# Attention 0 spread over tiles 3 to 6, SiLU in tile 7, and attentions 1 and 3 begun earlier

**Profiler page.** The page is one execution under the profiler, slowest core; times in us unless marked ns, Lnnn a source line. Parts: engine busy times, 40 slices in busy tenths (PEclk is TensorE's granted clock), DMA queues, the critical chain, the costliest instruction groups (busy, mean ns, idle before and its releaser), DMA issues.

```text
span 2934.2 us, 46921 instructions; the slowest of 8 cores (2914.9 to 2934.2 us)
## 1 busy us (share of the span) xinstructions
PE 2773.7 (95%) x12760; PEld 1265.7 (43%) x12760; DVE 1477.4 (50%) x2413; ACT 1782.2 (61%) x2950; POOL 337.4 (11%) x489
## 2 busy tenths in 40 slices
PE   7899999999999997988989999999999999999997
PEld 3344444444444443433434444444444444444443
DVE  4345656565556657567557625425325325414442
ACT  2235767576666756458568575674784885886321
POOL 1101213030302031042032000000000000000000
PEclk9999999999999999999999999999999999999998
DMA  9996667576666765765755745446346246325674
GB/s 172 206 275 177 193 177 201 156 227 176 205 194 177 203 178 158 211 191 162 230 150 158 226 118 179 148 126 205 102 128 206 83 116 185 104 78 145 196 213 143
DMA packets 181287, 504.52 MB, mean 172 GB/s; under 512 B 24268, under 2 KB 24460, under 8 KB 179448
## 3 DMA queue, kind: packets, MB, share of 16 engines
q1 hardware_dynamic: 153840, 399.62, 44.8%
q0 software_dynamic: 26624, 100.85, 15.3%
q10 hardware_dynamic: 576, 1.05, 0.1%
HBM read 450.33 MB, written 112.72 MB: 192 GB/s over the span
## 4 chain that ended last, share of the span: by engine, by line
PE 73%; DMA 7%; DVE 6%; ACT 6%; issue 6%; POOL 1%; ACTq 0%; DVEq 0%; SPq 0%; POOLq 0%
PE ps L1239 27%; PE ps L1254 18%; PE ps L1210 8%; PE ps L1219 7%; PE ps L1264 6%; PE ps L1337 4%; DMA AR<-gu 2%; DMA AR<-dn 2%; PE ps L1180 1%; PE ps L1312 1%; DMA AR<-h 1%; ACT AR L1540 1%; DVE AR L1702 1%; ACT AR L1421 1%; ACT L1540 1%
## 5 line engine op out<-in xcount | busy, mean ns | idle before, releaser
L1239 PE MATMUL ps<-AR 128*128 128x512 bf16 x5632 | 1365.3, 381 | 47.9 <-DVE AR L1903 16.5
L1239 PEld LDWEIGHTS ps<-AR 128*128 128x128 bf16 x5632 | 547.6, 98 | 696.1 <-issue 88.6
L1421 ACT ACTIVATE AR<-ps 128x512 bf16<-128x512 f32 (+3 forms) x1152 | 623.4, 565 | 182.1 <-PE ps L1210 147.0
L1254 PE MATMUL ps<-AR 128*128 128x512 bf16 x2816 | 710.4, 383 | 12.2 <-DMA AR<-dn1b 5.7
L1210 PE MATMUL ps<-AR 96*128 96x512 bf16 (+4 forms) x1152 | 421.9, 366 | 48.5 <-ACT AR L1421 29.9
L1219 PE MATMUL ps<-AR 128*96 128x512 bf16 (+6 forms) x1152 | 419.9, 364 | 2.3 <-DVE AR L1865 2.0
L1254 PEld LDWEIGHTS ps<-AR 128*128 128x128 bf16 x2816 | 275.4, 98 | 333.2 <-issue 29.6
L1903 DVE SCALAR_TENSOR_TENSOR AR<-AR,ps 128x512 f32<-128x512 f32 x198 | 135.9, 686 | 388.9 <-ACT AR L1542 388.0
L1376 ACT ACTIVATE AR<-ps 128x512 f32<-128x512 f32 x192 | 113.8, 593 | 227.1 <-PE ps L1254 117.4
L1542 ACT ACTIVATE AR<-ps 128x512 f32<-128x512 f32 x198 | 117.9, 596 | 195.1 <-PE ps L1239 186.9
L1899 DVE TENSOR_TENSOR AR<-AR,ps 128x512 bf16<-128x512 f32 x154 | 105.4, 686 | 258.2 <-ACT AR L1540 147.4
(11 more groups left out here) (150 smaller groups left out, 2248.1 us busy)
## 6 DMA issues: line engine op xcount, KB each, us to landing
AR<-gu2b SPq DMA_DIRECT2D x176, 512.0 KB, 4.1
AR<-gu1b SPq DMA_DIRECT2D x132, 512.0 KB, 4.5
AR<-dn2b SPq DMA_DIRECT2D x128, 352.0 KB, 3.1
AR<-dn1b SPq DMA_DIRECT2D x112, 352.0 KB, 3.9
h<-AR SPq DMA_DIRECT2D x128, 256.0 KB, 4.6
AR<-h SPq DMA_DIRECT2D x128, 256.0 KB, 4.5
AR<-xT SPq DMA_DIRECT2D x116, 256.0 KB, 5.9
AR<-woutb SPq DMA_DIRECT2D x32, 512.0 KB, 4.1
```

What stands on the lines that cost most here:

```text
L1239: ins = e.matmul(ps, lhsT=Wv[:, o:o + 128], rhs=XN[kc], start=kc == 0, stop=kc == 7)
L1254: ins = e.matmul(ps, lhsT=Wv[:, o:o + 128], rhs=HID[j], start=j == 0, stop=j == 21)
L1421: e.activation(out=pt(a, t)[:, qlo:T], in_=ps[:, qlo:T], func=AF.Exp, scale=SCALE).then_inc(s_p, 1)
```

**Old kernel.**

| what | value |
|---|---|
| median of three runs | 2940.94 us |
| the profiled execution: its own time; span of the core shown | 2935.76 us; 2934.2 us |
| spans of the eight cores | 2914.9 to 2934.2 us |
| TensorE (PE) busy | 2773.7 us (95%) |
| ScalarE (ACT) busy | 1782.2 us (61%) |
| VectorE (DVE) busy | 1477.4 us (50%) |
| GpSimd (POOL) busy | 337.4 us (11%) |
| share of TensorE in the chain that ended last | 73% |

**Reference program.**

```python
D_MODEL = 1024; BATCH = 8; SEQ = 4096; D_FF = 2816; LRU_WIDTH = 512
MLA_HEADS = 8; QK_NOPE_DIM = 64; QK_ROPE_DIM = 32; V_HEAD_DIM = 64; CHUNK = 64

def swiglu(x, w_gate, w_up, w_down):
    return (jax.nn.silu(x @ w_gate) * (x @ w_up)) @ w_down

def layer(h):
    h = h + 0.5 * rms_norm(swiglu(rms_norm(h, g1), ...), g2)          # first FFN
    h = h + rms_norm(hybrid_mixer(rms_norm(h, g3), ...), g4)
    return h + 0.5 * rms_norm(swiglu(rms_norm(h, g5), ...), g6)       # second FFN

# in the mixer: y_lru = rg_lru(conv(x_lru)) * gelu(gate); y_mla = 8-head attention;
# output = concatenate([y_lru, y_mla]) @ w_out. In the attention, a block of 128 queries:
sc = (einsum('bqhd,bkhd->bhqk', qn, k_nope) + einsum('bqhd,bkd->bhqk', qp, k_pe)) * scale
mask = key_chunk[None, :] <= q_chunk[:, None]     # chunk-causal, chunks of 64
p = softmax(where(mask, sc, -1e30)); out = einsum('bhqk,bkhd->bqhd', p, v)
```

**Modification.** Attention 0 leaves slots 3 to 11 of tile 7. Its four pairs of heads go one each into tiles 3, 4, 5 and 6, slots 24 to 28, with keys, queries, values and probabilities in places of their own (`KEYS0`, `QUERIES0`, `VALUES0`, `PT0`); heads are stored to DRAM (`YMd`) and loaded again in tile 7 for the output projection. `TG` becomes 8, so tile 7 uses the SiLU of ScalarE. Attention 1 runs in slots 1 to 11 of tile 8 instead of 3 to 11, its first loads being issued in tile 7's slot 25, and one reload of the latent projection's weights (in tile 7) goes. Attention 3 starts in slot 18 of tile 9 instead of 22. Weight conversions of tile 7 change slots. Cut here are the bank order, the semaphore counts that follow from the new numbering, and the reloading of the heads.

```diff
--- before.py
+++ after.py
@@ -44,7 +44,7 @@
 WRITE_BACK = (0, 8, 9, 11, 12, 13, 15, 5, 6, 7, 18, 19, 20, 21, 10, 1, 4, 14, 16, 17, 2, 3)
 INPUT_STEP = 7
 STORE_STEP = 16
-CONVERT = [(n, s) for n in range(2, NT) for s in (2, 9, 20, 25, 28)] + [(NT, s) for s in (6, 10, 17, 20)]
+CONVERT = [(n, s) for n in range(2, NT - 1) for s in (2, 9, 20, 25, 28)] + [(NT - 1, s) for s in (2, 6, 14, 17, 20)] + [(NT, s) for s in (6, 10, 17, 20)]
 DOWN_SLOT = (0, 1, 2, 3, 4, 5, 6, 0, 1, 2, 3, 4, 0, 1, 2, 3)
 MIXER_WEIGHTS = {1: ("lat", 0), 8: ("lru", 0), 14: ("q", 0), 18: ("lru", 1), 20: ("kv", 0), 22: ("lru", 2), 25: ("lru", 3)}
 WEIGHT_ORDER = [MIXER_WEIGHTS[s] for s in sorted(MIXER_WEIGHTS)]
...
@@ -139,14 +139,35 @@
     return 12 if n in LATE else 8
 
 
+EARLY = (3, 4, 5, 6)
+EARLY_SLOTS = (24, 25, 26, 27, 28)
+PAIR = 8 + LAG
+
+
+def score_step(a, t):
+
+    if a == 0:
+        return 8 * (t // PAIR) + t % PAIR if t % PAIR < 8 else None
+    return t if t < 32 * (a + 1) else None
+
+
+def value_step(a, t):
+
+    if a == 0:
+        return 8 * (t // PAIR) + t % PAIR - LAG if t % PAIR >= LAG else None
+    return t - LAG if t >= LAG else None
+
+
 def attention_slots(a):
 
     n = a + 7
-    if a < 2:
-        return [(n, s) for s in range(3, 12)]
+    if a == 0:
+        return [(n, s) for n in EARLY for s in EARLY_SLOTS]
+    if a == 1:
+        return [(n, s) for s in range(1, 12)]
     if a == 2:
         return [(n - 1, s) for s in (28, 29)] + [(n, s) for s in range(8)]
-    return [(n - 1, s) for s in range(22 if a == 3 else 18, 30)] + [(n, s) for s in range(8)]
+    return [(n - 1, s) for s in range(18, 30)] + [(n, s) for s in range(8)]
 
 
 def attention_steps():
@@ -154,6 +175,11 @@
     out = {}
     for a in range(NT):
         slots = attention_slots(a)
+        if a == 0:
+            m = len(EARLY_SLOTS)
+            for k, slot in enumerate(slots):
+                out[slot] = (0, PAIR * (k // m) + PAIR * (k % m) // m, PAIR * (k // m) + PAIR * (k % m + 1) // m)
+            continue
         weight = [10 if a == 2 and s >= 22 else 22 if s >= 22 else 16 for _, s in slots]
         total = 32 * (a + 1) + LAG
...
@@ -165,7 +191,7 @@
 
 
 ATT = attention_steps()
-TG = NT - 1
+TG = NT
 
 
 def key_units(a):
...
@@ -223,17 +249,17 @@
 def unit_loads():
 
     out = {}
-    for a in range(3):
+    for a in (1, 2):
         for u in key_units(a):
             old = unit_there(a, *u)
             if old is None:
-                slot = (a + 7, 0) if a < 2 else (NT, 24)
+                slot = (NT, 24) if a == 2 else (NT, 0) if unit_place(a, *u) == 3 else (NT - 1, 25)
             else:
                 slot = release_slot(a, unit_left(a, *old) - pairs_before(a) - 1 + LAG)
             out.setdefault(slot, []).append(("keys", a, u))
         for j in range(4):
             if j < 2:
-                slot = (a + 7, 0) if a < 2 else (NT, 24)
+                slot = (NT - 1, 25) if a == 1 else (NT, 24)
             else:
                 slot = release_slot(a, 4 * (a + 1) * (2 * j - 2) - 1)
             out.setdefault(slot, []).append(("queries", a, j))
...
@@ -503,6 +531,12 @@
         PT01 = [b16(o, T) for o in (54016, 30720, 31232, 31744)]
         PT2 = [b16(o, T) for o in (53760, 54272, 62208, 103936)]
 
+        KEYS0 = b16(81408, 1024).rearrange("p (h t) -> p h t", h=2)
+        QUERIES0 = b16(82432, 1024).rearrange("p (h t) -> p h t", h=2)
+        VALUES0 = b16(30720, 640).rearrange("p (s x) -> p s x", s=4)
+        HEADS0 = b16(82432, T)
+        PT0 = [b16(o, T) for o in (103936, 31360 - 128, 31744 - 256, 32000 - 384)]
+
         def unit_keys(a, p):
 
             return b16((UNITS if a < 2 else UNITS2)[p], 1024).rearrange("p (h t) -> p h t", h=2)
...
@@ -519,18 +553,22 @@
 
         def query(a, h, rows, qlo):
 
+            if a == 0:
+                return QUERIES0[0:rows, h % 2, qlo:T]
             return PAIR_Q[h // 2 % 2][0:rows, h % 2, qlo:T] if a < 3 else QT[0:rows, h, qlo:T]
 
         def key(a, h, kc, rows):
 
             at = slice((kc % 4) * 128, (kc % 4) * 128 + 128)
+            if a == 0:
+                return KEYS0[0:rows, h % 2, at]
             if streamed(a, kc):
                 return unit_keys(a, unit_place(a, h // 2, kc // 4))[0:rows, h % 2, at]
             return KT[kc // 4][0:rows, h, at]
 
         def pt(a, k):
 
-            return PT01[k % 4] if a < 2 else PT2[k % 4] if a == 2 else b16(ATT1 + 4096 + T * (k % 4), T)
+            return PT0[k % 4] if a == 0 else PT01[k % 4] if a == 1 else PT2[k % 4] if a == 2 else b16(ATT1 + 4096 + T * (k % 4), T)
 
         def rec(a, h):
...
@@ -1017,11 +1057,43 @@
                     else:
                         e.dma_start(out=unit_values(a, p), in_=Vd[t, :, :, 160 * j:160 * j + 160].rearrange("s p x -> p s x")).then_inc(d_un[p], 16)
 
+                def load_early(j):
+
+                    if j == 0:
+                        e.wait_ge(s_u, 44)
+                        e.wait_ge(*written_back(14))
+                        e.wait_ge(s_dn, 16)
+                        e.wait_ge(*down_written(11))
+                        for b in range(4):
+                            e.wait_ge(d_qts[b], 32)
+                        for b in (0, 1):
+                            e.wait_ge(d_kts[b], 32)
+                            e.wait_ge(d_vs[b], values_stored(1, 0))
+                        e.wait_ge(d_krs, 16)
+                    else:
+                        e.wait_ge(s_pv, 8 * j)
+                        e.wait_ge(d_bd, 16 * (j + 1))
+                    e.dma_start(out=KEYS0[96:100, :, :], in_=later[:, 0:1024].rearrange("p (h t) -> p h t", h=2)).then_inc(d_un[0], 16)
+                    e.dma_start(out=QUERIES0[96:100, :, :], in_=barred[:, 0:1024].rearrange("p (h t) -> p h t", h=2)).then_inc(d_un[0], 16)
+                    e.dma_start(out=KEYS0[0:64, :, :], in_=KTd[0, 2 * j:2 * j + 2, :, :].rearrange("h p t -> p h t")).then_inc(d_un[0], 16)
+                    e.dma_start(out=KEYS0[64:96, :, :], in_=KRd[0, :, :].unsqueeze(1).broadcast_to([32, 2, T])).then_inc(d_un[0], 16)
+                    e.dma_start(out=QUERIES0[0:96, :, :], in_=QTd[0, 2 * j:2 * j + 2, :, :].rearrange("h p t -> p h t")).then_inc(d_un[0], 16)
+                    e.dma_start(out=VALUES0, in_=Vd[0, :, :, 160 * j:160 * j + 160].rearrange("s p x -> p s x")).then_inc(d_un[0], 16)
+
+                def store_early(j):
+
+                    e.wait_ge(s_y, 2 * j + 2)
+                    e.dma_start(out=YMd[j, :, :], in_=HEADS0).then_inc(d_bd, 16)
...
@@ -1118,11 +1196,17 @@
                         if (n, s) in CONVERT:
                             e.wait_ge(s_u, 22 * n + min(s, 21))
                             convert(CONVERT.index((n, s)))
+                        if n in EARLY and s == 12:
+                            load_early(EARLY.index(n))
+                        if n - 1 in EARLY and s == 3:
+                            store_early(EARLY.index(n - 1))
                         if n in LATE:
-                            if s == 9:
+                            if n == NT - 1 and s == 14:
+                                load_barred()
+                            if s == (8 if n == NT - 1 else 9):
                                 load_yl(n - 7)
-                            if s == 12:
-                                reload_lat(n - 7)
+                            if n == NT and s == 12:
+                                reload_lat(1)
                             if s == 17:
                                 reload_projections(n - 7)
                         if n == NT and s == 25:
...
@@ -1187,14 +1271,17 @@
                     ps = take(("s", a, t))
                     if a < 3:
                         if kc == 0 and h % 2 == 0:
-                            e.wait_ge(d_qp[h // 2 % 2], 16 * (2 * a + h // 4 + 1))
-                        if h % 2 == 0 and kc % 4 == 0 and streamed(a, kc):
+                            if a == 0:
+                                e.wait_ge(d_un[0], 96 * (h // 2 + 1))
+                            else:
+                                e.wait_ge(d_qp[h // 2 % 2], 16 * (2 * a - 2 + h // 4 + 1))
+                        if a > 0 and h % 2 == 0 and kc % 4 == 0 and streamed(a, kc):
                             p, landed = unit_landed(a, h // 2, kc // 4)
                             e.wait_ge(d_un[p], landed)
                     elif kc == 0 and h % 4 == 0:
                         e.wait_ge(d_q[h // 4], 16 * (a - 2))
                     if t == 0:
...
@@ -1408,7 +1496,10 @@
                     G = pairs_before(a) + t
                     qlo = max(0, kc * 128 - a * T)
                     ps = bank(("s", a, t))
-                    if t == 0 and a < 3:
+                    if t == 0 and a == 0:
+                        e.wait_ge(s_dn, 16)
+                        e.wait_ge(*down_written(11))
+                    elif t == 0 and a < 3:
                         e.wait_ge(s_win, 6 * (a + 6))
                         if a == 2:
...
@@ -1839,7 +1930,7 @@
```

(61 more changed lines are left out.)

**Outcome.** The edit hardly moved the run time (-0.37%).

The changed kernel took 2932.14 us (median of seven runs) against 2944.52 us for the kernel before on the same chip; the ratio is 0.9963, 95% interval 0.9951 to 0.9975. That is faster by 0.37%, or 10.9 us of 2944.5, where 23 us were forecast. (The medians count all seven runs of each kernel; the ratio leaves out the two runs of the kernel before and the three of the changed kernel that were slow, 9 to 11% above the fastest.)

What follows compares the result with a forecast made beforehand. The prediction took TensorE to bound the kernel nearly everywhere (95% busy), so only its idle time and lost clock could be won. Its terms, 18 + 4 + 5 - 4 = 23 us, gave 2918 us, range 2903 to 2935.

Steps and rivals of the forecast that it cites:

- the head of tile 7: First 80 us of tile 7: moving attention and the second gate operation out leaves about 62 us, a gain of 18 us.
- the cost in tiles 3 to 6: Slots 24 to 28, with added attention steps and two normalisations a tile: a loss of about 1 us a tile, 4 us in all.
- The shared banks: Tiles 3 to 6: if PSUM banks not yet read stall TensorE 1.5 us in each of twenty slots, 30 us lost, 2944 us.
- attention 1: Over eleven slots instead of nine, it relieves a stretch where TensorE idles 3.9 of 20 us: a gain of 4 us.
- attention 3: Tile 9 before its down projection: four more slots of attention matmuls fill TensorE's idle time, later stretches shorten: 5 us gained.

**Why the prediction came out at half its size.**

**Measured outcome and main cause.** The kernel got faster by 0.37%, 10.9 us, and not by the 23 us forecast; 2932 us lies inside the range given, 2903 to 2935 us. Tile 7 won 23.0 us (it shrank by 32.3 us, of which 9.3 us of attention matmuls only moved to tiles 3 to 6). 15.8 us were lost again in slot 0 of tiles 4 to 7, the slot that follows each tile with two heads of attention 0. The cause of that loss is shown. VectorE's normalisation of the second head (3.4 us in slot 28) delays the product that ends VectorE's LRU chunk. GpSimd, which takes its instructions in order, waits for that product in order to store it before it adds the next rotary pair, and so a PSUM bank comes free late for TensorE's LRU projection, which waits 3.1 us. With that normalisation cut to 32 of 512 columns (the rest of it left out) the kernel ran at 0.9911 of the kernel before. With all work kept and only GpSimd's store moved one slot later in those four tiles, it ran at 0.9922. The change itself stands at 0.9963.

The Trainium skill, "PSUM — Partial Sum Buffer", section "Engine vs sequencer instructions", says that the queues of ScalarE, VectorE and GpSimd are strictly first in, first out. The trace agrees: the addition started 0.02 us after GpSimd's store had been issued, after 7.16 us of idle time.

**Right in size and place, with another wait at the end: the head of tile 7.** The prediction took 80 us of tile 7, where attention 0 lay and VectorE was busy for over 17 of 20 us, and forecast a gain of 18 us there. Slots 3 to 12, the same 80 us, won 17.9 us beside the moved matmuls. TensorE's waits for VectorE are gone: of each 20 us VectorE is now busy for 14. What is left is one wait for a block of gate and up weights, 3.1 to 6.5 us; the prediction had put about 4 us of idle time there, read from a stretch of tile 6, and a clock of 1.00, where it is 0.94 to 0.97. That the term came out so close is in part luck. The gain was put down to the attention and the cheaper gate together; with the tanh gate kept in tile 7 the ratio was 0.9965 and the head of the tile no longer, so with the attention gone the gate is worth nothing there.

**Not in the prediction: the end of tile 7.** Another 4.8 us came in slots 22 to 29, from shorter waits for down weight blocks. Up to 2 us of it may be the gate's; what brought the rest was not tried.

**Wrong, and the step that failed: the cost in tiles 3 to 6.** The prediction said "about 1 us a tile, 4 us in all", because ScalarE had room and the values come three steps after their scores. It was 15.8 us, four times as much. It asked whether the added work finds room on its own engines in its own slots, and it does: slots 24 to 28 got longer by 2.3 us a tile, the moved matmuls. It named "two normalisations a tile on VectorE" but did not ask what stands behind them. They stood in front of a chain VectorE, GpSimd, VectorE, TensorE, at whose end TensorE had waited only 0.6 us before, and then for ScalarE. The shared banks, which it took as its strongest risk, were not the cause: with banks, scores and exponentials unchanged and the normalisation cut, 11.3 of the 15.8 us went away.

**A second, small cost in the same step: the clock.** In slot 0 of tile 5 on core 0 the wait grew by 2.5 us (0.6 to 3.1), the slot by 4.0 us (8.1 to 12.1). The other 1.5 us are sixteen matmuls that took 5.18 instead of 3.63 us, at a mean granted clock of 0.68. But on two of six cores the clock stayed at 1.00 behind the same wait, and the slot still took 11.6 us, as a second wait of 0.88 us for VectorE's next rotary product came out. So the lower clock cost 0.5 to 0.8 us of the 4.0, an estimate of 2 to 3 us over the four slots. With the shorter waits of the two repairs (1.0 us with the normalisation cut, 1.75 us with the store moved) the clock stayed at 1.00 in this slot.

"TensorE: Matmul & The Clock Gate" of the Trainium skill, section "What's actually happening", says that the array runs at 1.2 GHz when it has been idle and at 2.4 GHz once busy. The Trainium skill, "TensorE: Matmul & The Clock Gate", section "Wait — 56ns, not 53.3ns?", says that at the lower level matmuls of 512 columns start 426.7 ns apart. The trace agrees with the second: behind the 3.1 us wait the seven weight loads from 784.75 to 787.31 us start 0.42 to 0.43 us apart. It agrees with the first on four of the six cores, and on the two others no lower level followed the same wait.

**Mis-sized: attention 1.** Forecast 4 us, came 0.9 us in tile 8. Two effects of opposite sign were taken for one. With the starts of attentions 1 and 3 put back, slots 1 to 11 of tile 8 took 84.4 us, against 88.6 with the early start and 90.2 before: the early start itself costs 3.2 to 4.2 us, and the gain came with what that run keeps, where the loads issued earlier are the likely part.

**Nearly right: attention 3.** Forecast 5 us. The early start is worth 4.3 to 5.4 us by the same run. Against the kernel before, tiles 9 and 10 show 2.5 us, as slot 0 of tile 9 got 1.5 to 1.7 us longer with either start: TensorE's wait there for the second rotary product grew from 1.5 to 2.2 us, and on five of six cores of the changed kernel the mean clock of the slot fell from 0.88 or 0.89 to 0.80 or 0.79. Why that wait grew stays open.

The terms as measured: 23.0 - 15.8 + 0.9 + 2.5 = 10.6 us, beside 10.9 us by the ratio.

**What to carry to other kernels.**

When work moves to an engine that is half idle, ask not whether it fits but what stands behind it in that engine's order, and follow that through every in-order queue to the next bank or buffer that the bounding engine takes. A store that waits for a late product should stand behind the short operations that other engines wait for; moving one such store by one slot in each of four tiles was worth nearly as much as taking most of the delaying work away (slot 0 fell by 10.8 us in all, and by 11.3 us). Count the start of the stage after the one that receives the work. And where a wait goes away, look for what bounds the stretch next: in slot 9 of tile 7 it was a weight block for which no core had waited before (whether earlier matmuls or the moved weight conversions brought that wait out was not tried).

**What the runs showed of the hardware.**

- The same wait of TensorE was not always followed by the lower clock level. Behind 3.1 us in slot 0 of tile 5 of the changed kernel the clock fell on four cores and stayed on two. Behind 2.3 to 2.4 us in tile 7 of the kernel with the stores moved it fell on two cores and stayed on four. Behind waits of up to 1.8 us in the other three of these slots it fell on none.
- Where the clock did not fall, the next wait in line was longer (0.88 us more), so slower matmuls cost less than their own added time: sixteen of them took 1.5 us longer on core 0, and the slot 0.5 us (12.1 against 11.6 us).
- VectorE's scan of 128x512 took 2.10 us in slot 0 of tiles 4 to 6 of the kernel with the stores moved, where an addition of GpSimd overlapped it, and 1.28 us in tile 7 of the same kernel and in all these slots of the changed kernel, where none did. The overlapped addition took 1.54 us instead of 1.28 us (tile 5, core 0).
- GpSimd is busy for 12% of the span, and yet where one store stands in its order decided 11 to 12 us of the time (by the slots, and by the ratios 0.9963 and 0.9922): an engine's share of busy time says nothing of what its queue holds back.
